# The first half of the latents' x: an earlier load, and its norm among the context's queries, keys and values

### What is the reference?

```python
def rms_norm(x, g):
    y = xf * lax.rsqrt(jnp.mean(xf * xf, axis=-1, keepdims=True) + EPS)
    return (y * g.astype(jnp.float32)).astype(x.dtype)

def trunk_layer(x, cond, layer, common, mix, ctx_kv):
    m = jax.nn.silu(cond) @ mod_w + mod_b
    sh1, sc1, g1, sh2, sc2, g2 = jnp.split(m[:, None, :], N_MOD, axis=-1)
    h = rms_norm(x, norm_g[0]) * (1 + sc1) + sh1
    mixed, kv = mixer_conv_diff(h, mix, layer, ctx_kv)    # layer 0
    x = x + g1 * rms_norm(mixed, norm_g[1])
    h = rms_norm(x, norm_g[2]) * (1 + sc2) + sh2
    gate, up = jnp.split(h @ w_gu, 2, axis=-1)
    ...

def mixer_conv_diff(h, p, layer, ctx_kv):
    proj = h @ w_in                                       # conv input, q, k, v
    ...
    if ctx_kv is None:
        k_all, v_all, new_kv = k, v, (k, v)               # context: k and v are outputs
    else:
        q, k = axial_rope(q), axial_rope(k)
        k_all = jnp.concatenate([k, ctx_kv[0]], axis=1)
        v_all = jnp.concatenate([v, ctx_kv[1]], axis=1)
```

### What does the change do?

SyncE issues the load of xe after the piece of the queries (`("in", 0, 2)`) has landed instead of that of the keys. The norm of xe leaves the 16 attention steps: its squares stand behind ScalarE's copies of the second group's queries and first keys, its sums behind TensorE's matmuls of the first group's keys, its root behind the second group's first keys, and its scaling and shift beside the copies of the values, one chunk for each value tile.

```diff
--- before.py
+++ after.py
@@ -553,11 +553,13 @@
                 for k in range(4 * cc, 4 * cc + 4) if sums else ():
                     sum_part(sums, k, 512, ALL)
 
-        def heads0(n, what, g):
+        def heads0(n, what, g, sums=None):
             wv = piece(("in", 0, n), 512)
             for c in range(4):
                 bk = bank((what, 0, g, c), ALL)
                 h_proj(bk, (what, 0, g, c), wv, c * 128, ("a", 0, g), hT[:, g], 0, 512, *([("used", ("in", 0, n))] if c == 3 and g == 1 else []))
+                for k in (2 * c, 2 * c + 1) if sums else ():
+                    sum_part(sums, k, 512, ALL)
 
         glu0(0, 0)
         glu0(1, 0, ("a", 0, 1))
@@ -565,8 +567,8 @@
         glu0(0, 1)
         glu0(1, 1)
         heads0(2, "q", 1)
-        for g in range(2):
-            heads0(3, "k", g)
+        heads0(3, "k", 0, ("a", 0, 2))
+        heads0(3, "k", 1)
         wv = piece(("in", 0, 4), 512)
         for g in range(2):
             for t in range(4):
@@ -616,14 +618,13 @@
                         m = e.matmul(bo[:, j * 129:j * 129 + 129], PP0[("P", 0, i, j)][:, q0:q0 + 128], vP[g][:, tt, h, 0:129], start=t == 0, stop=t == 1)
                 m.then_inc(*PE_DONE.mark(("O", 0, i, qt), *([("free", ("P", 0, i, j)) for j in range(2)] if qt == 1 else []), *(["attended0"] if i == 15 else [])))
 
-        pre_e, pre_t = prenorm2(("a", 0, 2)), prenorm2("aT")
+        pre_t = prenorm2("aT")
         p0_scores(0)
         for i in range(16):
             if i + 1 < 16:
                 p0_scores(i + 1)
             if i % 4 or i == 0:
                 p0_conv(i)
-            pull(pre_e, 1)
             pull(pre_t, 1 if i >= 5 else 0)
             if i % 2 == 1:
                 mod_piece(0, 4 + i // 2, (6,))
@@ -1167,12 +1168,19 @@
             sigmoid(("g", 0, 1, c), 512)
         for c in range(4):
             copy_out(qP[1][:, c, :], PS[("q", 0, 1, c)], ("q", 0, 1, c), ("q", 0, 1, c, "kept"))
+            square(("a", 0, 2), c, 512, xT[:, 2, c, :], ("xin", 2))
         for g in range(2):
             for c in range(4):
                 copy_out(M[:, g, c, :], PS[("k", 0, g, c)], ("k", 0, g, c), ("k", 0, g, c, "staged"))
+                if g == 0 and c < 2:
+                    for k in (4 + 2 * c, 5 + 2 * c):
+                        square(("a", 0, 2), k, 512, xT[:, 2, k, :], ("xin", 2))
+                if g == 1 and c == 0:
+                    rms_root(("a", 0, 2), 512)
         for g in range(2):
             for t in range(4):
                 copy_out(M[:, g, 4 + t, :], PS[("v", 0, g, t)], ("v", 0, g, t), ("v", 0, g, t, "staged"))
+                shifted(("a", 0, 2), 0, 0, 2, 4 * g + t, 512, hT[:, 2])
 
 
         def p0_exp(i):
@@ -1183,7 +1191,6 @@
             h, s = divmod(i, 4)
             head_in(("O", 0, i), hT[:, s // 2, 4 + h, (s % 2) * 256:(s % 2) * 256 + 256], *([("mix", 0, s // 2, 4 + h)] if s % 2 == 1 else []))
 
-        pre_e = prenorm2(("a", 0, 2), 2, lambda c: xT[:, 2, c, :], ("xin", 2), hT[:, 2])
         pre_t = prenorm2("aT", 2, xtt, ("xin", 3), hTT)
         p0_exp(0)
         for i in range(16):
@@ -1671,10 +1677,10 @@
         diag(0)
         for g in range(2):
             for t in range(4):
+                scaled(("a", 0, 2), 0, 1, 2, 4 * g + t, 512, xT[:, 2, 4 * g + t, :])
                 keep(("v", 0, g, t), vP[g][:, t, :, 0:128], M[:, g, 4 + t, :].rearrange("p (h e) -> p h e", h=4))
 
 
-        pre_e = prenorm2(("a", 0, 2), 2, lambda c: xT[:, 2, c, :], ("xin", 2))
         pre_t = prenorm2("aT", 2, xtt, ("xin", 3))
         w.wait_ge(*ready("lam"))
         for i in range(16):
@@ -1962,7 +1967,7 @@
             e.dma_start(out=t[:, :], in_=d[:, :]).then_inc(*CONSTS.mark16("consts"))
         w.wait_ge(*ready(("landed", ("mod", 0, 1))))
         x_in(1, xT[:, 1, :, :], xp_d[1])
-        w.wait_ge(*ready(("landed", ("in", 0, 3))))
+        w.wait_ge(*ready(("landed", ("in", 0, 2))))
         x_in(2, xT[:, 2, :, :], xe_d)
         for g in range(2):
             for c in range(4):
```

### What does the profiler show before the change?

One profiled execution on the slowest core, in us unless ns is written; L12 is line 12 of the kernel. 1 busy time (PEld: TensorE's weight loads), 2 busy tenths in 40 slices (PEclk: granted clock), 3 DMA queues, 4 the chain that ended last, 5 costly groups with the idle time before them and its releaser, 6 DMA issues.

```text
span 1350.9 us, 21428 instructions; the slowest of 8 cores (1335.7 to 1350.9 us)
## 1 busy us (share of the span) xinstructions
PE 1175.0 (87%) x7570; PEld 586.8 (43%) x7570; DVE 526.2 (39%) x1088; ACT 624.2 (46%) x1181; POOL 93.5 (7%) x178
## 2 busy tenths in 40 slices
PE   1589757988878999999899999968888799999995
PEld 0234424444445444444344454424445365555543
DVE  1222547671763353022256113355675421012248
ACT  2343657746777653211147449547495511221132
POOL 1000001000000000000111011101000011000000
PEclk9989968999889999999999999969887999999998
DMA  9829946563659444440567668536303054324413
GB/s 171 166 48 210 183 112 125 85 123 63 102 101 165 81 80 75 79 79 16 86 108 129 115 112 155 97 67 108 63 1 63 1 99 66 62 48 74 65 35 133
DMA packets 38008, 126.66 MB, mean 94 GB/s; under 512 B 7696, under 2 KB 10896, under 8 KB 31376
## 3 DMA queue, kind: packets, MB, share of 16 engines
q0 software_dynamic: 27104, 103.43, 45.7%
q1 hardware_dynamic: 10800, 21.85, 5.1%
HBM read 217.16 MB, written 11.53 MB: 169 GB/s over the span
## 4 chain that ended last, share of the span: by engine, by line
PE 69%; DMA 9%; DVE 9%; ACT 7%; issue 5%; DVEq 0%; ACTq 0%; SPq 0%; POOLq 0%
PE ps L399 37%; PE ps L504 14%; PE ps L467 5%; PE ps L405 3%; DMA v<-s_m 2%; DVE s_tdve L1423 2%; PE ps L705 2%; PE ps L394 2%; DMA s_ring<-modw 2%; DMA s_x<-xp 2%; DVE s_x L1425 1%; DVE s_tdve L1415 1%; PE ps L822 1%; DMA s_gnt<-gn 1%; DMA s_m<-xt 1%
## 5 line engine op out<-in xcount | busy, mean ns | idle before, releaser
L399 PE MATMUL ps<-s_h,s_ring 128*128 128x512 bf16 (+1 forms) x2736 | 567.8, 366 | 22.0 <-DMA s_ring<-w_in 9.6
L399 PEld LDWEIGHTS ps<-s_h,s_ring 128*128 128x128 bf16 x2736 | 266.8, 99 | 306.8 <-issue 41.6
L1590 DVE TENSOR_TENSOR s_r<-s_tact,ps 128x512 bf16<-128x512 f32 (+1 forms) x114 | 72.4, 636 | 364.1 <-PE ps L399 335.7
L504 PE MATMUL ps<-s_r,s_ring 128*128 128x512 bf16 (+1 forms) x912 | 187.3, 361 | 4.9 <-DMA s_ring<-w_down 4.3
L1113 ACT ACTIVATE s_tact<-ps 128x512 f32<-128x512 f32 (+1 forms) x132 | 73.8, 560 | 227.5 <-PE ps L399 227.3
L990 ACT ACTIVATE s_m<-ps 128x512 f32<-128x512 f32 (+2 forms) x128 | 70.6, 551 | 149.3 <-PE ps L504 74.4
L504 PEld LDWEIGHTS ps<-s_r,s_ring 128*128 128x128 bf16 x912 | 88.9, 98 | 95.4 <-issue 9.1
L394 PE MATMUL ps<-s_sqr,s_ones 128*128 128x512 bf16 (+1 forms) x200 | 71.3, 394 | 41.2 <-ACT s_sqr L968 39.9
L968 ACT ACTIVATE s_sqr<-s_m 128x512 bf16<-128x512 f32 (+1 forms) x104 | 60.5, 592 | 87.8 <-DVE s_m L1598 65.1
L467 PE MATMUL ps<-s_h,s_ring 128*128 128x512 bf16 (+1 forms) x384 | 86.8, 373 | 2.3 <-ACT s_m L990 1.1
L968 ACT ACTIVATE s_sqr<-s_x 128x512 bf16<-128x512 f32 (+1 forms) x96 | 56.5, 607 | 56.5 <-DVE s_x L1425 38.5
(11 more groups left out here) (129 smaller groups left out, 1057.4 us busy)
## 6 DMA issues: line engine op xcount, KB each, us to landing
s_ring<-w_gu POOLq DMA_DIRECT2D x66, 512.0 KB, 6.5
s_ring<-modw POOLq DMA_DIRECT2D x24, 1024.0 KB, 11.5
s_ring<-w_down POOLq DMA_DIRECT2D x48, 352.0 KB, 5.5
s_ring<-w_in POOLq DMA_DIRECT2D x10, 1024.0 KB, 9.5
s_ring<-w_out POOLq DMA_DIRECT2D x8, 1024.0 KB, 8.7
s_x<-xp SPq DMA_DIRECT2D x2, 2048.0 KB, 22.7
s_ring<-w_q POOLq DMA_DIRECT2D x4, 1024.0 KB, 9.6
yT<-s_x SPq DMA_DIRECT2D x16, 256.0 KB, 2.0
```

Source lines behind the costliest of these rows:

```text
L399: m = e.matmul(out, wv[:, k, c0:c0 + 128], h[:, k, s0:s0 + W], start=k == 0, stop=k == 7)
L504: m = e.matmul(bk[:, 0:W], wv[:, j, :], hid(l, j, g, W), start=j == 0, stop=j == JH - 1)
L1590: e.tensor_tensor(hid(l, j, g, W), TA[ks][:, 0:W], PS[ku][:, 0:W], ALU.mult).then_inc(*DVE_DONE.mark(("hid", l, g, j), ("free", ku), ("fre ...
```

### What were the times without the change?

| | us |
|---|---|
| time, median of 3 executions | 1350.82 |
| the profiled execution's own time | 1352.44 |
| its span on the slowest core (core 3) | 1350.9 |
| spans of the 8 cores | 1335.7 to 1350.9 |
| TensorE matmuls busy, of the span | 1175.0 (87%) |
| ScalarE busy | 624.2 (46%) |
| VectorE busy | 526.2 (39%) |

### What happened to the run time?

Run time stayed within half a per cent, down by 0.43%.

| | before | after |
|---|---|---|
| time, median of 15 executions each, us | 1351.02 | 1345.83 |
| ratio of the times, 95% interval | | 0.9957 (0.9947 to 0.9967) |
| span of the slowest core in the profile, us | 1350.9 (core 3) | 1343.9 (core 5) |
| spans of the 8 cores, us | 1335.7 to 1350.9 | 1329.1 to 1343.9 |

The kernel is faster by 0.43%, 5.8 us of 1350.8, where 13.7 us were forecast: right in direction and less than half in size. The time lies just inside the stated range of 1328 to 1346 us, at its far end.

What follows compares the result with a forecast made beforehand. The prediction took transfers, the waits for value stores and then xt in layer 0's context attention, as the bound. 9.7 us from xe's load plus 4 us from the shifts made 13.7 us off 1350.8: 1337 us, 1328 to 1346 in 8 of 10 cases.

Steps and rivals of the forecast that it cites:

- the load of xe leaves the crowded stretch: Layer 0's context attention: issued at about 72 us, not 102.26 us, its 2 MB free 9.3 to 10.1 us of crowded transfers.
- 6 us of stall: Layer 0's context attention: reaching the stall about as before, it would still have some 6 us of it left.
- the stall still to come hides the eight sums on TensorE: Keys of layer 0: the moved norm's eight sums cost TensorE 1.7 us, but the later stall hides that.
- ScalarE and VectorE keep up with TensorE in the keys and values: Keys and values: their norm parts fit between tiles every 1.75 us; falling behind was the strongest way to slower, 1354 us.
- the shifts taken out of the attention give back 4 us: Four attention steps behind the stall, ScalarE nearly full: removing eight shifts (5.00 us) gives back about 4 us.
- about as before: Layer 0's context attention: it was to reach the stall at about the same time, so some 6 us of it stay.
- those that might take the freed bandwidth: Modulation pieces: should the freed bandwidth go to them and not the value stores, little of the gain is left.

### Why was the prediction right in direction and wrong in size?

The main cause of the measured outcome: the earlier load of the first half of the latents' x (xe) is worth 10.8 us, and moving its norm gave 5.0 us of that back. With the norm taken out of its steps, the attention frees its weight ring sooner, and two 1 MB pieces of the modulation's weights, numbers 7 and 8, are loaded together with the second half of the latents' x (xt, 2 MB). The last part of xt then lands 23.4 us after it is asked for instead of 14.7 us, and this keeps a stall alive that the load alone had removed. With only piece 8 asked for 6 to 8 us later and everything else as in the change, the kernel took 0.9892 of the time before, against 0.9957 for the change itself: 14.6 us off and not 5.8 us. Times "after the first value tile" below are counted from the first of the context's value tiles, as means of the eight cores.

- That the load of xe leaves the crowded stretch and goes where the engines are idle: right. It landed in 7.8 to 9.2 us instead of 17.5 to 20.9 us. The prediction's term was 9.7 us; with this part of the change alone the kernel came to 0.992 of before, 10.8 us. The way there was not as told. The sum took the bytes' transfer time as the gain and left 6 us of stall. In fact xt was asked for 10 us earlier and shared the engines with less, its last part landed 15 us earlier (39.7 us after the first value tile against 55.1), and the whole stall went. What bounded the gain was the stall's length, 12.4 us of ScalarE's time before: the attention ended 11.7 us earlier, by the start of the third of the latents' value tiles behind it (100.1 us against 111.8).
- That the stall still to come hides the eight sums on TensorE: wrong. The value stores now follow the value tiles, and xt follows the stores, so the stall comes later with the tiles. With 24 more matmuls in the keys, 5.2 us, the kernel took 5.7 us more. By this the sums' 1.7 us are paid in full; they were not measured by themselves.
- That ScalarE and VectorE keep up with TensorE in the keys and values: right. The key tiles of the first group come every 2.16 us, which is TensorE's 8 + 2 matmuls, and xt was issued 25.8 us after the first value tile with the norm there and 25.0 us without.
- That the shifts taken out of the attention give back 4 us: right in kind. Behind the stall the attention took 54.3 us instead of 56.6 us, 2.4 us less. Where there is no stall, the whole norm's absence counts, 5.3 us: the attention ended 94.8 us after the first value tile with the norm moved and the pieces of weights held back, and at 100.1 us with the norm left in the steps.
- The step that failed: the prediction took the attention to reach the stall "about as before" and asked nothing of what a quicker attention sets off. It reaches its steps 1 and 3 about 4 us sooner than with the load alone, and those steps release the loads of pieces 7 and 8: 22.8 and 29.0 us after the first value tile on most cores instead of about 27 and 34 us. xt is issued at 25.8 us, between them, and its last part takes 8.7 us longer. The prediction did name the pieces as those that might take the freed bandwidth, but its sum held nothing for them. So the norm's move, entered as 4 us gained, lost 5.0 us. These 9.0 us, less the 1.1 us by which the load gained more than its term, are the 7.9 us between the forecast of 13.7 us and the measured 5.8 us.

The sum as it was: -11.7 us in the attention from the load, +3.5 us from the norm's move (103.6 us against 100.1: ScalarE starts on xt 5.7 us later, and the steps behind that take 2.2 us less), +1.7 us of sums: -6.5 us, where the times say -5.8 us.

That the pieces' bytes are what slows xt was shown from four sides. The last part of xt landed 8.8 us after it was asked for with the pieces from number 7 on held until then, 9.9 us with pieces 7 to 9 cut to an eighth of their bytes, 13.9 us with piece 7 alone 5 us later, and 13.8 us with piece 8 alone 6 to 8 us later. All four kernels were faster than the change by 6 to 9 us (ratios 0.9902, 0.9911, 0.9902 and 0.9892 to before). So it isn't which of them is asked for first.

The DMA engines' time adds up. In the 23.4 us of the change, packets of the weights took 16.2 us of all 16 engines and xt's own 6.9 us; with piece 8 later, 6.9 and 6.2 us of 13.8 us; with the pieces held back, none and 5.7 us of 8.8 us. By the queues' prices (5.99 us for a casting MB) the two pieces are 12.6 us; the rest of the 16.2 us fits piece 9, which is asked for 12 to 17 us behind xt, while the last of xt has still to land. The Trainium skill, "DMA: Bandwidth & Descriptors", section "Queues, rings and completion order", says that each DMA engine goes round between the queue rows that have work, packet by packet. The trace agrees: in 18 us in which both queues moved, the engines took 259 packets of the weights and 282 of xt's queue. As a packet of the weights took 0.67 us and one of xt 0.40 us, xt had 39% of the engines. What was asked for ahead of xt also counts for its start: its first packet moved 4.3 us after the request in the change, with piece 7 ahead of it, and 1.5 us after it with the load alone. When both pieces came 3 to 4 us behind xt, it had moved a good part of its bytes before they began, and 5.7 us of weights' packets fell into its 13.9 us.

### What carries over to other kernels?

When work is taken out of a stage, look at what that stage releases. A ring of weights that is refilled as its pieces are used turns a faster stage into an earlier load, and if a transfer on the critical chain is issued at the same time, the gain goes into it; hold the loads that nobody waits for yet until it has landed. And a wait "still to come" hides added work only if it doesn't start from that work: follow the chain from the end of the stall back to its beginning before taking a cost as hidden.

### What did the runs show of the hardware that was not expected?

- The 2 MB load of xt, in two transfers, had all landed 8.0 to 10.0 us after its issue with nothing else asked for. It took 12.5 to 14.6 us with one 1 MB casting piece asked for up to 5 us ahead of it, 12.4 to 16.2 us with one 1 to 3 us behind it, and 21.9 to 25.3 us with one up to 5 us ahead and one 2 to 6 us behind. With both 1 to 6 us behind it took anything from 9.0 to 17.5 us. The load of xe landed in 7.8 to 9.2 us in the quiet stretch and in 17.5 to 20.9 us in the crowded one.
- Two queues with work took turns almost packet for packet (259 and 282 packets in 18 us), so the queue with the slower packets, 0.67 us against 0.40 us, had the larger share of the engines, 60.5% against 38.8%.
- A load that casts float32 to bfloat16 costs the DMA engines twice as much for each byte written (5.99 us for a MB) as a plain one (2.95 us): GB/s written understate what such a queue takes, and the share of busy engines is the better guide.
